# Moving the value loads of a dilated-attention encoder layer between stages, with new SBUF places at its entry

## The chip, the cores and the metric

The kernel runs on all eight cores of one Trainium2 chip. Each core computes 832 rows of output on its own; the cores exchange nothing. The metric is the device time of the slowest core in microseconds; a profiled execution takes one run apart, on its slowest core, here core 3.

## What is computed

One encoder layer over a prompt of 4096 rows and a sample of 2048 rows, width 1024, in float32:

```python
h = rmsnorm(x, norm_g)
q, k, v, g_attn, u, g_four = split(h @ w_in)           # q and k normalised per head
for window, dil in ((128, 1), (512, 4), (2048, 16)):   # 12 heads of 64
    o, lse = dilated_window_attention(q, k, v, rel_bias, window, dil)
attn = sum over the three of softmax(lse) * o          # then times silu(g_attn)
four = real(fft2(u)) @ w_four                          # then times silu(g_four)
y = x + concat(attn, four) @ w_out
```

In the attention each query sees 64 keys on either side, at distances that are multiples of the dilation. A bias on the distance is added to the scores.

## The kernel before

Three functions run one after the other, each with a hand-written order for every engine: `project`, `attention`, `combine`. What one writes for the next goes through scratch tensors in DRAM (`scratch_k`, `scratch_q`, `scratch_v`, `scratch_gate`, `scratch_four`, `scratch_o`). Tiles are placed by a stack: a function's tiles start where those of the function before started, so that a tile of `attention` may lie on one of `project`, and has to wait for its last reader.

`project` multiplies the rows of the window by the weights in 39 jobs and computes the Fourier branch between them. It ends with stores of the last gate rows and of seven tiles of the Fourier branch (L450, L483).

`attention` goes through six pairs of heads. In each pair come three stages, dilation 16, 4 and 1 (d = 0, 1, 2), of four steps each: a step has two units (one in the last step of dilation 1), and a unit is 128 queries of both heads. So there are 72 steps. A step q goes through these operations, which the engines run a few steps apart:

- `score(q)` on TensorE (L1344), queries times keys, into `ps_s`;
- `add_bias(q)` on DVE (L1457), which adds the bias, writes `p`, and the least score into `o`;
- `exponents(q)` on ACT (L1410);
- `turn_p(q)` on TensorE (L1362), transposes into `ps_t`;
- `copy_half(q)`, once on ACT (L1421) and once on DVE (L1469), which writes `p_t`;
- `weigh(q)` on TensorE (L1383), the product with V (`v_low`, `v_high`) into `ps_o`; the first step of a stage waits for the stage's V load;
- `copy_o(q)` on ACT (L1427) or DVE (L1475), into `o`.

TensorE took two steps at a time: two scores, two transposes and two products, in the order turn, score, score, turn, weigh, weigh. POOL packs queries and keys for dilation 16 and 4, reorders keys for dilation 1 (`pack`), builds the bias (`fill_bias`) and splits the output weights in two parts (`split_w_out`).

SP issues all loads and stores in one queue. At the end of each stage it waits until the outputs are copied, stores them (L1215), loads a piece of the output weights (L1177) and the next pair's bias lines of this dilation (L1168), and then the next pair's V of this dilation (L1172), into the only buffer of that dilation. Keys (L1158) follow within the first stage of a pair.

`combine` takes seven tiles of 128 rows: it loads the three outputs (L1544), gates and Fourier rows (L1550, L1551), weighs the three on DVE and ACT (L1675 to L1703, L1630), transposes (L1597), splits into a high and a low part (L1640, L1708), multiplies by the output weights (L1608), adds x and stores. On DVE the shares of tile 1 stand ahead of the split of tile 0.

Of the kernel before, what the change touches and what calls it, by code (L numbers as in the profile page):

```python
# [19 lines left out]
F32R = mybir.dt.float32r  # L20
# [3 lines left out]
P = 128  # L24
# [144 lines left out]
def build(nc, io):  # L169
    core = Core(nc, io)  # L170

    with core.keep, nc.Block() as core.block:
# [6 lines left out]
        core.w_hi, core.w_lo = (core.sb(core.keep, "out_" + n, [P, KC, D], F32R) for n in ("w_hi", "w_lo"))  # L179
        attention(core)  # L180
# [102 lines left out]
def project(core):  # L283
# [29 lines left out]
    with ExitStack() as st:  # L313
# [7 lines left out]
        for c in (1, 2, 0):  # L321
            split_tiles(w_hi, w_lo, "w", c, WIDTH[c])
# [4 lines left out]
        split_tiles(w_hi, w_lo, "w", 3, WIDTH[3])  # L327
        split_tiles(x_hi, x_lo, "x", last, P)
        gain, rel = sb("gain", [P, KC]), sb("rel", [BUCKETS + 1, NH])
# [5 lines left out]
        head_rows = sb("head_rows", [P, 3 * DA])  # L335
# [3 lines left out]
        chan_w = sb("chan_w", [P, 2, 2, P])  # L339
        f_rows = [sb(f"f_rows{i}", [P, U_PIECE]) for i in range(2)]  # L340
# [10 lines left out]
        with ExitStack() as place:  # L351
            stage = [core.sb(place, f"p_stage{i}", [P, IN_PART, BANK]) for i in range(STAGES)]
        with ExitStack() as place:
            f_hi, f_lo = ([core.sb(place, f"p_{n}{i}", [P, U_PIECE], F32R) for i in range(2)] for n in ("f_hi", "f_lo"))
        y_t = core.sb(st, "p_y_t", [P, 2, 2, OWN])
        assert y_t.shape[1] * y_t.shape[2] * y_t.shape[3] <= STAGES * IN_PART * BANK
# [198 lines left out]
        core.products_done = (mm_done[3], JOBS)  # L555
# [549 lines left out]
def attention(core):  # L1105
# [7 lines left out]
    v_in, stored, raw_in, bias_done = ([S(f"{n}{i}") for i in range(n_d)] for n in ("v_in", "stored", "raw_in", "bias_done"))  # L1113
# [9 lines left out]
    with ExitStack() as st:  # L1123
        sb = lambda n, shape, dt=F32: core.sb(st, "a_" + n, shape, dt)
        k_t = sb("k", [P, WIN])
        q_t = [sb(f"q{i}", [P, OWN]) for i in range(2)]
        q_packed = {dil: sb(f"q_packed{dil}", [P, BLOCKS[dil], HD]) for dil in DILS[:2]}
        raw, mask, bias = sb("raw", [P, 2, RAW_W]), sb("mask", [P, BIAS_W]), sb("bias", [P, 2, BIAS_W])
        frames = (LANES, GROUP, FRAMES_1)
        v_low, v_high = [sb("v_low0", [P, frames[0], VW])], [sb("v_high0", [P, frames[0], VW])]  # L1130
# [3 lines left out]
        k_4, k_1 = sb("k_4", [P, 4, KEYS_4]), sb("k_1", [P, KEYS_1])  # L1134
        for d in range(1, n_d):
            o.append(sb(f"o{d}", [P, GROUP, OW]))
            v_low.append(sb(f"v_low{d}", [P, frames[d], VW]))
            v_high.append(sb(f"v_high{d}", [P, frames[d], VW]) if d < n_d - 1 else v_low[d])
        w_raw = [sb(f"w_raw{i}", [P, D // 2]) for i in range(2)]
# [4 lines left out]
        n_loads = [len(value_loads(dram, 0, d, v_low[d], v_high[d])) for d in range(n_d)]  # L1144
# [5 lines left out]
        def _(sp):  # L1150
# [19 lines left out]
            def load_values(pair, d):  # L1170
                for to, have in value_loads(dram, pair, d, v_low[d], v_high[d]):
                    sp.dma_start(to, have).then_inc(v_in[d], 16)  # L1172
# [25 lines left out]
            for d in range(1, n_d):  # L1198
                sp.wait_ge(high_cleared[d], 1)
                load_values(0, d)  # L1200
            for pair in range(PAIRS):
# [8 lines left out]
                for d in range(n_d if pair + 1 < PAIRS else n_d - 1):  # L1210
# [6 lines left out]
                    if k is not None:  # L1217
                        load_w_out(k)
                    if pair + 1 < PAIRS:
                        load_bias(pair + 1, d)  # L1220
                        load_values(pair + 1, d)
# [17 lines left out]
        def _(pool):  # L1239
# [52 lines left out]
            for dil in DILS[:2]:  # L1292
                pool.memset(q_packed[dil][:], 0.0).then_inc(padded, 1)
            pool.wait_ge(padded, 2)
# [3 lines left out]
            pool.memset(v_low[0][:, LANES // 2:, :], 0.0).then_inc(high_cleared[0], 1)  # L1298
            pool.memset(v_high[0][:], 0.0).then_inc(high_cleared[0], 1)
# [5 lines left out]
            pack(0, 0)  # L1305
# [475 lines left out]
```

## Time and profile before

| what | us |
|---|---|
| median of 3 runs (lowest, highest) | 1049.77 (1047.96, 1053.96) |
| the profiled execution | 1057.33 |
| its span on core 3, the slowest | 1055.5 |
| span of core 6, the fastest | 1032.9 |
| TensorE busy in the span | 966.0 (92%) |
| DVE, ACT, POOL busy | 443.2, 440.9, 176.2 |
| share of the DMA engines, first product to 941 | 0.77 |

Projection and Fourier branch run to about 718, attention to about 941, the output to the end. Times are counted from the start of the span. A wait is idle time of an engine just before an instruction, put down to what came last; "issue" is idle time for which the profile shows no reason. The chain of waits is the work that ended last, followed back from the last instruction. A window gives busy time, granted clock of TensorE and share of the 16 DMA engines in a stretch.

### The profile page before, as it was taken

Reading aid. Unit: us, or ns where it says so; the run is one execution under the profiler, and the core shown is the slowest. Engines: PE = TensorE matmul, PEld = TensorE weight load, DVE = VectorE, ACT = ScalarE, POOL = GpSimd, SP = SyncE. Lnnn points to the kernel's source line nnn. Section 1 sums busy time; section 2 is a strip of 40 time slices with the busy share of each in tenths; the row PEclk is TensorE's granted clock in tenths of the full one; section 3 lists DMA queues with packets and bytes.
Section 4 is the critical chain, followed back from the end, with each engine's and each line's share of the span. In section 5 each row is a group of like instructions: output and inputs, shape, how many; then the busy total and the mean of one; then the engine's idle time right before and its main releaser. Section 6 shows DMA issues by size and latency. Waiting matters only on the chain.

```text
span 1055.5 us, 21043 instructions; the slowest of 8 cores (1032.9 to 1055.5 us)
## 1 busy us (share of the span) xinstructions
PE 966.0 (92%) x8506; PEld 816.8 (77%) x8506; DVE 443.2 (42%) x1376; ACT 440.9 (42%) x980; POOL 176.2 (17%) x239
## 2 busy tenths in 40 slices
PE   4999999999999999999889989995988878866998
PEld 3888888888888888888777769984867767755786
DVE  4732313233132322323553332123756746657871
ACT  5532323233223332334465433234766756743330
POOL 0000000000000000000113413325456554520000
PEclk9999999999999999999989999997989989996999
DMA  7676554564644524445877746557788878758742
GB/s 232 182 153 148 123 149 94 153 159 99 175 120 120 133 81 134 128 128 155 220 231 215 216 172 176 141 164 203 204 212 209 204 197 224 184 141 241 228 151 70
DMA packets 131804, 175.93 MB, mean 167 GB/s; under 512 B 12027, under 2 KB 95035, under 8 KB 131708
## 3 DMA queue, kind: packets, MB, share of 16 engines
q1 hardware_dynamic: 124796, 153.62, 54.8%
q0 software_dynamic: 6912, 20.98, 6.8%
q8 instruction: 67, 1.10, 0.5%
q14 instruction: 29, 0.24, 0.1%
HBM read 123.65 MB, written 50.91 MB: 165 GB/s over the span
## 4 chain that ended last, share of the span: by engine, by line
PE 79%; DMA 6%; DVE 6%; issue 4%; ACT 2%; SPq 2%; POOL 1%; ACTq 0%; POOLq 0%; DVEq 0%
PE p_ps L590 50%; PE a_ps_o L1383 7%; PE out_ps_y L1608 5%; PE a_ps_s L1344 5%; PE a_ps_t L1362 4%; DMA p_stage<-w_in 3%; PE p_ps_f L637 3%; PE p_ps_t L607 2%; DVE p_w_lo L941 2%; DVE p_x_lo L891 1%; PE p_ps_f L621 1%; ACT p_x_hi L726 1%; DMA out_o<-scratch_o 1%; DMA scratch_g<-p_g_out 1%; SPq L483 1%
## 5 line engine op out<-in xcount | busy, mean ns | idle before, releaser
L590 PE MATMUL p_ps<-p_w_hi,p_x_hi 128*128 128x512 f32 (+1 forms) x1016 | 371.9, 366 | 18.8 <-DVE p_w_lo L941 17.5
L590 PE MATMUL p_ps<-p_w_lo,p_x_hi 128*128 128x512 f32 (+1 forms) x1016 | 365.0, 359 | 0.0
L590 PE MATMUL p_ps<-p_w_hi,p_x_lo 128*128 128x512 f32 (+1 forms) x1016 | 365.0, 359 | 0.0
L590 PEld LDWEIGHTS p_ps<-p_w_hi,p_x_hi 128*128 128x128 f32 x1016 | 193.9, 191 | 52.9 <-issue 20.0
L590 PEld LDWEIGHTS p_ps<-p_w_hi,p_x_lo 128*128 128x128 f32 x1016 | 193.4, 190 | 29.0
L590 PEld LDWEIGHTS p_ps<-p_w_lo,p_x_hi 128*128 128x128 f32 x1016 | 193.9, 191 | 26.4
L1410 ACT ACTIVATE a_p<-a_p,a_o 128x192 f32<-128x192 f32 (+1 forms) x276 | 102.0, 440 | 39.7 <-DVE a_o L1457 39.6
L904 DVE TENSOR_REDUCE p_sums<-p_head_rows 128x12 f32<-128x768 f32 x30 | 28.6, 953 | 188.0 <-ACT p_head_rows L739 187.8
L739 ACT ACTIVATE p_head_rows<-p_ps 128x512 f32<-128x512 f32 (+1 forms) x58 | 28.4, 490 | 183.7 <-PE p_ps L590 183.7
L891 DVE TENSOR_TENSOR p_x_lo<-p_x_t,p_x_hi 128x1024 fp32r<-128x1024 f32 x39 | 47.7, 1223 | 136.1 <-ACT p_x_hi L726 135.8
L386 POOL DMA_DIRECT2D p_f_rows<-scratch_u x32 | 16.4, 523 | 515.2 <-DMA scratch_u<-p_u 491.7
L781 ACT ACTIVATE p_rows<-p_ps,p_rstd 128x512 f32<-128x512 f32 (+1 forms) x66 | 37.1, 572 | 140.4 <-PE p_ps L590 80.5
L1457 DVE CUSTOM_DVE_ANT_0 a_p<-a_ps_s,a_bias 128x192 f32<-128x192 f32 (+1 forms) x276 | 80.7, 348 | 18.2 <-PE a_ps_s L1344 16.2
L1383 PE MATMUL a_ps_o<-a_v_low,a_p_t 128*64 128x65 f32 x1440 | 74.1, 230 | 0.9 <-issue 0.9
L1469 DVE COPY a_p_t<-a_ps_t 128x512 f32<-128x512 f32 x72 | 48.2, 669 | 62.5 <-PE a_ps_t L1362 55.4
L1362 PE MATMUL a_ps_t<-ident,a_p 64*128 64x64 f32 (+3 forms) x1104 | 53.5, 236 | 17.9 <-issue 10.3
L1362 PEld LDWEIGHTS a_ps_t<-ident,a_p 64*128 64x128 f32 (+2 forms) x1104 | 42.5, 137 | 33.4 <-issue 30.2
L1383 PEld LDWEIGHTS a_ps_o<-a_v_low,a_p_t 128*64 128x64 f32 x1440 | 62.5, 143 | 4.3 <-issue 1.6
L1344 PE MATMUL a_ps_s<-a_k,a_q_packed 64*64 64x180 f32 (+1 forms) x768 | 44.6, 355 | 11.7 <-issue 7.7
L1383 PE MATMUL a_ps_o<-a_v_high,a_p_t 128*64 128x65 f32 x768 | 50.2, 232 | 2.6 <-issue 2.6
L1421 ACT ACTIVATE a_p_t<-a_ps_t 128x512 f32<-128x512 f32 x72 | 41.1, 571 | 26.4 <-PE a_ps_t L1362 21.8
L1280 POOL TENSOR_TENSOR a_bias<-a_mask,a_raw 128x180 f32<-128x180 f32 (+2 forms) x36 | 35.0, 994 | 96.4 <-DMA a_raw<-scratch_line 85.5
(125 smaller groups left out, 1172.1 us busy)
## 6 DMA issues: line engine op xcount, KB each, us to landing
p_x_t<-x_t SPq DMA_DIRECT2D x39, 512.0 KB, 5.6
p_x_rows<-x_rows SPq DMA_DIRECT2D x39, 512.0 KB, 6.7
p_stage<-w_in SPq DMA_DIRECT2D x20, 512.0 KB, 7.9
a_k<-scratch_k SPq DMA_DIRECT2D x24, 360.0 KB, 7.4
scratch_k<-p_head_rows SPq DMA_DIRECT2D x22, 384.0 KB, 3.6
out_o<-scratch_o SPq DMA_DIRECT2D x21, 396.0 KB, 6.7
scratch_g<-p_g_out POOLq DMA_DIRECT2D x32, 256.0 KB, 3.4
a_v_low<-scratch_v SPq DMA_DIRECT2D x12, 520.0 KB
```

The source lines that it names most:

```text
L590: ins = pe.matmul(bank(c, j)[:, 0:WIDTH[c]], a[s][:, k, :], b[c][:, k, :], start=(k == 0 and n == 0), stop=(k == KC - 1 and n == 2))
L781: act.activation(out, have, ACT.Silu if is_own(j) else ACT.Copy, scale=rstd[j % 2][:, NH:]).then_inc(taken[c], 1)
L891: dve.tensor_tensor(x_lo[s][:].rearrange("p k n -> p (k n)"), x_t[s][:], x_hi[s][:].bitcast(F32).rearrange("p k n -> p (k n)"), ALU.subtra ...
L1280: ins = pool.tensor_tensor(bias[:, e, at].rearrange("p (m n) -> p m n", n=n), past, have, ALU.add)
L1344: ins = pe.matmul(ps_s[q % 2][e][half * HD:(half + 1) * HD, 2 * P * i:2 * P * i + u.w], query, u.keys(k_t[rows], k_4[rows], k_1[rows], hal ...
L1362: ins = pe.transpose(ps_t[half][0:keys.stop - keys.start, at:at + HD], p[q % RING][rows, i, e, keys], core.ident[rows, rows])
L1383: ins = pe.matmul(ps_o[q % 2][cols, i * VW + e * (HD + 1):i * VW + (e + 1) * (HD + 1)], p_t[half][q % TURNED][:, part, i, e, :], values[d] ...
L1410: ins = act.activation(at, at, ACT.Exp, bias=o[d][:, u.u, LOW_AT + e:LOW_AT + e + 1], scale=-1.0)
L1421: act.activation(p_t[0][q % TURNED][:, :, 0:n].rearrange("p t i e c -> p t (i e c)"), ps_t[0][:].rearrange("p (t c) -> p t c", t=2)[:, :, ...
L1457: dve.tensor_tensor_reduce(p[q % RING][:, i, e, PAD:PAD + u.w], ps_s[q % 2][e][:, 2 * P * i:2 * P * i + u.w], bias[:, e, u.bias_at:u.bias_ ...
L1469: dve.tensor_copy(p_t[1][q % TURNED][:, :, 0:n].rearrange("p t i e c -> p t (i e c)"), ps_t[1][:].rearrange("p (t c) -> p t c", t=2)[:, :, ...
L1608: ins = pe.matmul(ps_y[2 * s + c][:], a[s][:, k, :], b[:, k, c * BANK:(c + 1) * BANK], start=(k == 0 and n == 0), stop=(k == KC - 1 and n ...
```

## The change

1. V of dilation 4 gets two buffers, one for even and one for odd pairs. It is loaded a pair ahead, at the end of the stage of dilation 1; in pair 0 also at the end of dilation 4, for pair 1.
2. V of dilation 16 for the next pair is issued at the end of the stage of dilation 4, not of dilation 16. V of dilation 1 keeps its place, behind V of 4.
3. Of the first output tile, the rows of pairs 0 to 4 are loaded in the last pair at the end of dilation 16, into a tile `first_o` that lives from before `attention`; the rows of pair 5 follow when they are stored. The first tile's gates come behind them.
4. The tiles of `project` and `attention` are placed anew, so that `p_t` and the packed queries of dilation 4 lie on tiles that are free earlier. ACT's and DVE's first copies no longer wait for the last stores of `project`; DVE waits for them at the first bias of dilation 4. POOL packs for dilation 4 before those stores land. DVE's first clearing waits for the last Fourier mix in place of the last product.
5. TensorE, ACT and DVE go step by step: turn(q+1), score(q+3), weigh(q).

```diff
@@ -177,6 +177,8 @@
         core.w_hi, core.w_lo = (core.sb(core.keep, "out_" + n, [P, KC, D], F32R) for n in ("w_hi", "w_lo"))
+        core.first_o = core.sb(core.keep, "out_o0", [P, len(DILS), PAIRS, OW])
+        core.first_in = core.sem("first_in")
         attention(core)
...
-        core.products_done = (mm_done[3], JOBS)
+        core.mixes_done = (mix_done, OWN_TILES)
...
+        q_packed, w_raw = {4: sb("q_packed4", [P, BLOCKS[4], HD])}, [sb("w_raw0", [P, D // 2])]
+        gap = sb("gap", [P, 2 * KC * WIDTH[3] - n_d * PAIRS * OW - BLOCKS[4] * HD - D // 2])
...
+            if d == 1:
+                v_low.append([sb(f"v_low{d}{i}", [P, frames[d], VW]) for i in range(2)])
+                v_high.append([sb(f"v_high{d}{i}", [P, frames[d], VW]) for i in range(2)])
...
             for d in range(1, n_d):
-                sp.wait_ge(high_cleared[d], 1)
+                sp.wait_ge(high_cleared[d], 2 if d == 1 else 1)
                 load_values(0, d)
...
+            def load_first_tile(d):
+                if d:
+                    sp.wait_ge(stored[0], 16 * n_stores[0] * PAIRS)
+                    load_first_outputs(0, slice(PAIRS - 1, PAIRS))
+                    return
+                for i in range(n_d):
+                    sp.wait_ge(stored[i], 16 * n_stores[i] * (PAIRS - 1))
+                    load_first_outputs(i, slice(0, PAIRS - 1))
...
                     if pair + 1 < PAIRS:
                         load_bias(pair + 1, d)
-                        load_values(pair + 1, d)
+                    if d == 1 and pair + 1 < PAIRS:
+                        load_values(pair + 1, 0)
+                    if d == 1 and pair == 0:
+                        load_values(1, 1)
+                    if d == 2 and pair + 2 < PAIRS:
+                        load_values(pair + 2, 1)
+                    if d == 2 and pair + 1 < PAIRS:
+                        load_values(pair + 1, 2)
...
-            for j in range(STEPS // 2):
-                turn_p(2 * j + 1)
-                for h in range(2):
-                    if here(2 * j + 3 + h):
-                        score(2 * j + 3 + h)
-                if here(2 * j + 2):
-                    turn_p(2 * j + 2)
-                for h in range(2):
-                    weigh(2 * j + h)
+            for q in range(STEPS):
+                if here(q + 1):
+                    turn_p(q + 1)
+                if here(q + 3):
+                    score(q + 3)
+                weigh(q)
...
             def copy_half(q):
                 n = len(units[q])
                 act.wait_ge(p_turned, q + 1)
-                if q == 0:
-                    for rows_stored, count in (core.queries_stored, *core.rows_stored):
-                        act.wait_ge(rows_stored, count)
...
+                if q == GROUP_STEPS:
+                    for rows_stored, count in (core.queries_stored, *core.rows_stored):
+                        dve.wait_ge(rows_stored, count)
                 dve.wait_ge(scored, q + 1)
...
+            core.store_last(0)
+            sp.wait_ge(*core.outputs_stored[1])
+            core.load_first_outputs(1, slice(PAIRS - 1, PAIRS))
+            sp.wait_ge(*core.last_stored[0])
+            core.load_first_outputs(2, slice(PAIRS - 1, PAIRS))
             sp.wait_ge(*core.scored)
+            sp.wait_ge(*core.w_split)
             load_gates(0, 0)
```

Three places in the engines' order, before and after. First SP, from the end of dilation 16 in a pair to its V loads of dilation 4 (a row is line, kind, what is written from what, partitions x elements). Before:

```order
L1215 DMA scratch_o<-a_o 52x1056 x2
L1177 DMA a_w_raw<-w_out 128x512
L1168 DMA a_raw<-scratch_line 64x2x180 x2
L1172 DMA a_v_low<-scratch_v 128x1040
L1172 DMA a_v_high<-scratch_v 52x1040
L1172 DMA a_v_low<-scratch_v 64x1040
L1172 DMA a_v_high<-scratch_v 116x1040
L1215 DMA scratch_o<-a_o 104x2x528
L1177 DMA a_w_raw<-w_out 128x512
L1168 DMA a_raw<-scratch_line 64x2x192 x2
L1172 DMA a_v_low<-scratch_v 128x2x520
L1172 DMA a_v_high<-scratch_v 104x2x520
```

After, the same stretch:

```order
L1239 DMA scratch_o<-a_o 52x1056 x2
L1188 DMA a_w_raw<-w_out 128x512
L1179 DMA a_raw<-scratch_line 64x2x180 x2
L1239 DMA scratch_o<-a_o 104x2x528
L1188 DMA a_w_raw<-w_out 128x512
L1179 DMA a_raw<-scratch_line 64x2x192 x2
L1183 DMA a_v_low<-scratch_v 128x1040
L1183 DMA a_v_high<-scratch_v 52x1040
L1183 DMA a_v_low<-scratch_v 64x1040
L1183 DMA a_v_high<-scratch_v 116x1040
```

V of dilation 16 (rows of 1040) has moved behind the bias of dilation 4, where V of dilation 4 (2x520) stood.

Second POOL, at the entry of attention, after it has packed the queries of dilation 16 for pair 0. Before:

```order
L1258 COPY a_q_packed<-a_q 128x2x2x52 x4
L1308 MEMSET a_v_high 128x1040
L1309 MEMSET a_v_low 128x130
L1262 COPY a_k<-a_k 128x1440
L1266 COPY a_q_packed<-a_q 128x256
```

After:

```order
L1291 COPY a_q_packed<-a_q 128x2x2x52 x4
L1340 MEMSET a_q_packed 128x1024
L1295 COPY a_k<-a_k 128x1440
L1299 COPY a_q_packed<-a_q 128x256
L1299 COPY a_q_packed<-a_q 128x4x40
```

The clearing of V, which waits for the last stores of `project`, stood ahead of the packing for dilation 4 and now stands behind it.

Third SP, from the last pair's store of dilation 4 into `combine`. Before:

```order
L1215 DMA scratch_o<-a_o 104x2x528
L1537 UNCONDITIONAL_BRANCH
L1550 DMA out_gate<-scratch_gate 128x1024
L1551 DMA out_four<-scratch_four 128x256
L1227 DMA scratch_o<-a_o 128x2x132
L1544 DMA out_o<-scratch_o 128x6x132 x3
```

After:

```order
L1239 DMA scratch_o<-a_o 104x2x528
L1213 DMA out_o<-scratch_o 128x132
L1566 UNCONDITIONAL_BRANCH
L1260 DMA scratch_o<-a_o 128x2x132
L1213 DMA out_o<-scratch_o 128x132 x2
L1579 DMA out_gate<-scratch_gate 128x1024
```

Of the first tile only three loads of one pair's rows are left behind the last store, and its gates come after them.

## Rows read from the trace of the kernel before

**Rows 1.** The page: span.

```profile
span 1055.5 us, 21043 instructions; the slowest of 8 cores (1032.9 to 1055.5 us)
```

**Rows 2.** Waits of TensorE, 650 to 1056: us in total, times, longest.

```profile
PE a_ps_s L1344 <- issue: 13.7, 8, 3.7
PE a_ps_t L1362 <- issue: 10.3, 6, 3.2
...
PE a_ps_o L1383 <- issue: 3.5, 3, 2.1
```

**Rows 3.** Timeline of ACT and TensorE at the entry: start, duration, instruction, idle before.

```profile
720.12 4.14 ACT L1410 ACTIVATE a_p<-a_p,a_o 128x180 f32<-128x180 f32 x12 [0.35 <-DVE a_o L1457]
728.83 0.60 ACT L1421 ACTIVATE a_p_t<-a_ps_t 128x512 f32<-128x512 f32 x1 [4.57 <-DMA scratch_gate<-p_rows]
...
729.72 1.12 PE L1362 MATMUL a_ps_t<-ident,a_p 64*128 64x64 f32 x16 [7.22 <-DVE a_p_t L1469]
...
734.46 1.56 PE L1344 MATMUL a_ps_s<-a_k,a_q_packed 64*64 64x192 f32 x16 [2.22 <-POOL a_q_packed L1266]
```

**Rows 4.** The chain that ended last: start, duration, work and count of its records.

```profile
737.07 3.66 PE a_ps_o L1383 x64
...
747.64 0.65 PE a_ps_t L1362 x16
748.29 2.02 PE a_ps_o L1383 x64
750.95 1.46 PE a_ps_s L1344 x32
...
764.80 3.20 issue
...
826.07 2.02 PE a_ps_o L1383 x64
...
839.10 2.02 PE a_ps_o L1383 x64
```

**Rows 5.** Timeline of SP's issues, core 3, end of pair 2 and pair 3.

```profile
832.28 0.59 SPq L1172 DMA_DIRECT2D a_v_low<-scratch_v  x1
...
854.78 0.58 SPq L1172 DMA_DIRECT2D a_v_low<-scratch_v  x1
...
869.00 0.31 SPq L1215 DMA_DIRECT2D scratch_o<-a_o  x1
```

**Rows 6.** Windows, core 3: length, busy times PE to POOL, granted clock, DMA share, GB/s.

```profile
768.00:772.00 4.00, 4.00 (x61) 2.97 (x62) 1.84 (x9) 1.81 (x5) 3.60 (x4) 0.57 0.92 158
...
865.00:867.00 2.00, 2.00 (x38) 1.88 (x38) 1.07 (x4) 1.16 (x4) 2.00 (x3) 0.50 0.26 100
```

**Rows 7.** Timeline of SP's issues, core 6, pair 3.

```profile
841.39 0.86 SPq L1172 DMA_DIRECT2D a_v_low<-scratch_v  x1
...
855.50 0.31 SPq L1215 DMA_DIRECT2D scratch_o<-a_o  x1
```

**Rows 8.** A window on core 6, as above.

```profile
852.00:853.00 1.00, 1.00 (x20) 0.88 (x18) 0.77 (x2) 0.74 (x2) 1.00 (x1) 0.50 0.23 83
```

**Rows 9.** DMA, 737 to 941: rate; then an issue: count, size, us to landing.

```profile
DMA packets 26425, 40.03 MB, mean 196 GB/s; under 512 B 2105, under 2 KB 15049, under 8 KB 26378
...
a_v_low<-scratch_v SPq DMA_DIRECT2D x5, 455.0 KB, 7.3
```

**Rows 10.** Timeline at the start of the output: SP, DVE and TensorE.

```profile
940.95 2.60 SPq L1544 DMA_DIRECT2D out_o<-scratch_o  x3
...
949.86 0.17 DVE L1675 TENSOR_TENSOR out_least<-out_o 128x12 f32<-128x12 f32 x1 [8.83 <-DMA out_o<-scratch_o]
...
957.68 0.17 DVE L1675 TENSOR_TENSOR out_least<-out_o 128x12 f32<-128x12 f32 x1 [0.66 <-DMA out_o<-scratch_o]
...
961.13 0.77 PE L1608 MATMUL out_ps_y<-out_w_hi,out_m_hi 128*128 128x512 f32 x1 [2.09 <-DVE out_m_lo L1708]
...
990.20 0.79 PE L1608 MATMUL out_ps_y<-out_w_hi,out_m_hi 128*128 128x512 f32 x1 [2.42 <-DVE out_m_lo L1708]
```

More of the change, by code:

```diff
@@ L326, in project @@
         second = sb("second", [P, RADIX, 2 * NJ])
-        split_tiles(w_hi, w_lo, "w", 3, WIDTH[3])
         split_tiles(x_hi, x_lo, "x", last, P)
+        with ExitStack() as place:
+            stage = [core.sb(place, f"p_stage{i}", [P, IN_PART, BANK]) for i in range(STAGES)]
+        with ExitStack() as place:
+            f_hi, f_lo = ([core.sb(place, f"p_{n}{i}", [P, U_PIECE], F32R) for i in range(2)] for n in ("f_hi", "f_lo"))
+        y_t = sb("y_t", [P, 2, 2, OWN])
+        rest = sb("rest", [P, STAGES * IN_PART * BANK - 4 * OWN])
+        chan_w, f_rows = sb("chan_w", [P, 2, 2, P]), [None, sb("f_rows1", [P, U_PIECE])]
+        head_rows = sb("head_rows", [P, 3 * DA])
         gain, rel = sb("gain", [P, KC]), sb("rel", [BUCKETS + 1, NH])
@@ L1112, in attention @@
         [S(f"packed{i}") for i in range(len(DILS))])
-    v_in, stored, raw_in, bias_done = ([S(f"{n}{i}") for i in range(n_d)] for n in ("v_in", "stored", "raw_in", "bias_done"))
+    stored, raw_in, bias_done = ([S(f"{n}{i}") for i in range(n_d)] for n in ("stored", "raw_in", "bias_done"))
+    v_in = [two(f"v_in{i}") for i in range(n_d)]
     tail_copied = S("tail_copied")
@@ L1432, in _ @@
             copy_half(0)
-            for j in range(STEPS // 2):
-                if j:
-                    copy_o(2 * j - 1)
-                for h in range(2):
-                    if here(2 * j + 1 + h):
-                        copy_half(2 * j + 1 + h)
-                    if here(2 * j + 3 + h):
-                        exponents(2 * j + 3 + h)
+            for q in range(STEPS):
+                if q and q % 2 == 0:
+                    copy_o(q - 1)
+                if here(q + 1):
+                    copy_half(q + 1)
+                if here(q + 3):
+                    exponents(q + 3)
             copy_o(STEPS - 1)
@@ L1486, in _ @@
             copy_half(0)
[L1487 to L1495 removed]
+            for q in range(STEPS):
+                if q and q % 2 == 1:
+                    copy_o(q - 1)
+                if here(q + 1):
+                    copy_half(q + 1)
+                if here(q + 3):
+                    add_bias(q + 3)
 def combine(core):
@@ L1521, in combine @@
         w_hi, w_lo = core.w_hi, core.w_lo
-        o = [sb(f"o{i}", [P, n_d, PAIRS, OW]) for i in range(2)]
+        o = [core.first_o, sb("o1", [P, n_d, PAIRS, OW])]
         gate = [sb(f"gate{i}", [P, D]) for i in range(2)]
```

95 lines of the change are left out of this document (43 added, 52 removed).

## The prediction

> **What bounds the kernel now.** The execution taken apart spans 1055.5 us [rows 1] and took 1057.33 us with what lies around the span; the median of the runs shown is 1049.77 us. I make every sum as a difference on that execution and carry it to the median.
>
> I read the waits of TensorE first. After the projection, 27.5 us of its idle time carry the label "issue" before scores, transposes and products with values [rows 2]: the engine had nothing to wait for that the profile shows. Next the timeline at the entry of attention [rows 3]: the second group of transposes waits 7.22 us, until ACT's first copy of a transposed block, which itself waited for the projection's last gate rows to be stored; then the first score of dilation 4 waits 2.22 us for POOL's packing. Third the chain [rows 4]. Where nothing stalls, two steps of attention are 2.02 (values) + 2 x 0.65 (transposes) + 1.46 us (scores) = 4.78 us, and from 747.64 to 752.41 they follow one another without a gap. So TensorE is the bound of a step, and a step is 2.39 us. Whatever comes on top of that is stall. So the question for each edit is what TensorE then waits for.
>
> **Entry (new SBUF homes).** The copy that waited for the stores [rows 3] waits no longer; the wait for the stores now stands on DVE in front of the first bias of dilation 4, behind it DVE's later copies. POOL's packing for dilation 4 no longer stands behind the stores either. What is late next: ACT's exponentials, 12 in 4.14 us from 720.12, so 0.345 us each. DVE's clearing now waits for the last Fourier mix rather than the last product, which I put at 0.5 us; the exponentials then end at 724.8, the copy (0.60) at 725.4, transposes and one score (0.65 + 0.73) at 726.8. So the first product with values starts near 727 where it started at 737.07 [rows 4]: 10 us at full clock. Before, the transposes at 729.72 took 1.12 and the first two products 3.66 us against 2.02, so TensorE ran at half clock there; if half of it stays, 6.5 us is left. I take **-8.5**, ends -6 and -10. The stores land at 728.8 and the first bias of dilation 4 is due about then, so the moved wait costs nothing; POOL's second clearing (the second V buffer, about 1 us) delays pair 0's V of 4 by as much, to land near 738, when it is due.
>
> **Order of steps.** TensorE issues the same transposes, scores and products, now one step at a time; ACT's order is the same, one copy of DVE moves forward. ACT needs 4 x 0.345 + 0.60 + about 0.2 = 2.2 us a step against TensorE's 2.39, so I cost it at nothing. That cover is thin; without it each tenth of a microsecond a step is 7 us over 72 steps (below).
>
> **V of dilation 16 issued a stage later.** Before, it was issued when dilation 16's output was stored, two stages ahead of its use. Now it stands where V of dilation 4 stood. I place both ends from rows. The last product of dilation 4 in pair 2 ends at 826.07 + 2.02 = 828.09 [rows 4], and the first V load that follows was issued at 832.28 [rows 5]: **4.2 us** for copying the outputs, their store, a weight load and two bias loads, all of which stay in front. The next pair's first product starts at 839.10 [rows 4], 11.0 us after 828.09, without a stall. The new order does one group of transposes and one score less ahead of it (0.65 + 0.73), so it is due after **9.6 us**. In between is only 5.4 us for the load to land.
>
> How long does it take to land? It is four loads, 128, 52, 64 and 116 partitions of 4160 bytes, 1.5 MB. In pair 3, core 3 issues it from 854.78, and what SP issues next comes at 869.00 [rows 5]; between 865 and 867 the DMA share still is 0.26 [rows 6]. So it took over 12.2 us, with keys ahead of it in the queue. On core 6, the fastest, it is issued from 841.39 and nothing follows until 855.50 [rows 7], and between 852 and 853 the share still is 0.23 [rows 8]: over 11.6 us. The nearest low end is a load of 455 KB that landed after 7.3 us [rows 9]; the high end is 14.2, the start of SP's next work at 869.00. In its new place no keys lie ahead of it, so I take **12 us**, nearest to its own rows.
>
> A share of 0.26 is about four of 16 engines, so the end of this load does not run on the whole array. The Trainium skill (DMA: Bandwidth & Descriptors, "Why a DMA increments its semaphore by 16 and not by 1") says that a load uses the largest number of engines up to 16 that divides its outer dimension: 116 partitions go to four. By that rule the tail is 29 rows on each of four engines in a quiet stretch too, and +28 below stands; the mean rate alone would make it +5.5, a rival below. The trace agrees with the rule, as far as 0.26 tells.
>
> So TensorE stands at the first product of each of pairs 1 to 5 for 4.2 + 12 - 9.6 = 6.6 us, 33 us in all. Some of that it lost before: the "issue" gap of 3.20 us at 764.80 [rows 4] lies in the same stretch, and with about half a microsecond in each other pair I take off 5. **+28**; ends +5.5 (7.5 us) and +39 (14.2 us). After a gap of that length TensorE runs slow: after the one that ended at 768.00 the granted clock was 0.57 of full for 4 us [rows 6], mostly the 1.2 GHz level, so 1.7 us are lost. Five such: **+8.5**.
>
> **V of dilation 4 a pair ahead, two buffers.** Same bytes; it moves from the stage that V of 16 now takes into the next pair's first stage, where it has a pair to land. Of itself nothing. But dilation 4's stage loses V of 16 and keeps only the end of the keys, and TensorE's "issue" gaps lay mostly in the two stages where loads are thick. Of 27.5 us of such gaps [rows 2] some 22 remain after the 5 taken above. No row tells how many go; ends 0 and all 22, with their five slow stretches of 1.7 us. I take half: -11 - 4 = **-15**.
>
> **First output tile.** Five sixths of its rows, 1 MB, load in the last pair, where no V is loaded, which costs nothing. But the tile's gate rows (0.6 MB), issued earlier before, now stand behind the last stores. Before, its first work began at 949.86 after loads issued from 940.95 [rows 10]; now I expect 947. The second tile's rows, at 957.68, gate the first output product at 961.13 just the same, because DVE and ACT take tile 1's shares before they split tile 0, and those loads gain only what 0.35 MB takes, under 2 us. The 2.42 us wait at 990.20 follows the third tile's loads, behind them in the queue. **-2**, ends 0 and -4.
>
> **Sum.** -8.5 + 28 + 8.5 - 15 - 2 = +11: 1068 us on the execution shown, **1061 us** on the median.
>
> **Rivals.**
> - *The load lands by its bytes.* 1.5 MB at the 196 GB/s of the stage [rows 9] is 7.5 us; TensorE then waits 2.1 us a pair, +5.5 in place of +28: 1038 us. For it: the stage it moves to is quieter. Against: both cores' rows [rows 6, 8].
> - *The wait swallows the gaps.* With TensorE standing for 6.6 us a pair, the queue empties, and all 22 us and their slow stretches go: 15 us less, 1046 us. This is the other side of the forecast: it is decided where the two later stages of pairs 1 to 4 keep under 3 us of gaps each, for then the load's wait is paid with them. For it: pair 0, after its entry wait, runs gap-free at 747.64 to 752.41 [rows 4]. Against: the keys and V of 4 then come together in the first stage.
> - *The gaps stay.* They carry no releaser [rows 2], so nothing shows that they hang on loads; if they don't, none goes: +15, 1076 us. Beside it stands a page of the Trainium skill (Runtime: NRT & Kernel Launch, "Instruction fetch mechanics"): crossing from one block of instructions to the next is mostly hidden. By that rule the gaps would not be fetches that loads delay; no row here decides it.
> - *The entry does not do what it says*, since DVE stands before dilation 4's bias until the stores land: each microsecond that they land after 729 is lost again, at most the 8.5: 1069 us. Or ACT becomes the bound of a step, 7 us for 0.1 us a step.
>
> **How the numbers follow.** Forecast 0.52; load by its bytes 0.12; gaps swallowed 0.17; gaps stay 0.12; entry or ACT 0.07. Its own spread is some 10 us. The range 1043 to 1077 reaches to the second and third rival and leaves out the first. A measurement of this kernel tells about 0.5% (5 us) from no change. Slower by more: the forecast mostly (0.45), the third and fourth rivals (0.19), little of the second: 0.66. Within: 0.15, from the forecast's low edge and the second rival. Faster: the first rival and half of the second, 0.19.
>
> **What would show it.** A wait of 5 to 8 us at the first product of pairs 1 to 5, ended by the V load (or called issue), with a granted clock of 0.5 after it; the first product with values at 726 to 730; fewer "issue" gaps in dilation 4's stage; the first output tile's first DVE work some 9 us after the last product or less. I am wrong if V of 16 lands within 6 us of its issue, or if the time from the first product to the first output tile's work is no longer than the 213 us of before (737.07 to 949.86).

## The result and the profile after

The changed kernel takes 1072.83 us (median of four executions, 1071.75 to 1074.27). Its ratio to the kernel before is 1.0202, interval 1.0157 to 1.0246: slower by 2%, 23 us on the median, where 11 were forecast; the range ended at 1077. The page of the profiled execution (1072.02 us, core 7):

```profile
span 1070.2 us, 21046 instructions; the slowest of 8 cores (1057.4 to 1070.2 us)
```

The waits of TensorE on that core, from 650 on (us in total, times, longest):

```profile
PE a_ps_o L1421 <- DMA a_v_high<-scratch_v: 42.2, 5, 9.1
PE out_ps_t L1625 <- DVE out_mix L1736: 12.4, 1, 12.4
...
PE a_ps_o L1421 <- issue: 3.2, 3, 1.6
PE a_ps_t L1400 <- ACT a_p_t L1453: 1.4, 1, 1.4
```

Against [rows 2] two things have changed. Five waits for V of dilation 16 have come, and the "issue" gaps before scores, transposes and products are down from 27.5 us to 3.2. One of the five waits, in the chain of work that ended last (start, duration, work and count of its records):

```profile
797.02 0.32 SPq L1239
...
797.87 1.64 SPq L1179
...
800.20 0.58 SPq L1183
...
803.61 10.84 DMA a_v_high<-scratch_v
...
814.49 2.00 PE a_ps_o L1421 x32
816.50 1.04 PE a_ps_t L1400 x11
817.54 1.49 PE a_ps_s L1382 x16
...
820.93 0.81 PE a_ps_s L1382 x16
821.74 1.08 PE a_ps_o L1421 x32
822.82 0.65 PE a_ps_t L1400 x16
823.47 0.81 PE a_ps_s L1382 x16
```

SP issues the store, the weights and the bias, then V from 800.20. The load's last piece lands after 10.84 us, and only then does the first product of pair 2 start. That product takes 2.00 us and at full clock 1.08. From 820.93 on nothing stalls, and a step is 0.81 + 1.08 + 0.65 = 2.54 us. In [rows 4] two steps were 4.78, so 2.39 each. The wait itself in TensorE's timeline (start, duration, instruction, idle before), and the window behind it (columns as in [rows 6]):

```profile
814.49 0.49 PE L1421 MATMUL a_ps_o<-a_v_low,a_p_t 128*64 128x65 f32 x4 [8.34 <-DMA a_v_high<-scratch_v]
```

```profile
814.50:818.50 4.00, 4.00 (x63) 3.52 (x64) 1.12 (x2) 0.60 (x1) 0.71 (x1) 0.50 1.09 250
```

The granted clock is 0.50, the 1.2 GHz level, for the first 4 us after the wait. Over the five waits of all eight cores it is 0.53 on the mean of these 4 us (0.50 to 0.64). The entry, answering to [rows 3], in the timeline of ACT and TensorE:

```profile
723.01 4.48 ACT L1445 ACTIVATE a_p<-a_p,a_o 128x180 f32<-128x180 f32 x12 [0.90 <-DVE a_o L1491]
...
727.40 0.57 ACT L1453 ACTIVATE a_p_t<-a_ps_t 128x512 f32<-128x512 f32 x1
728.07 1.11 PE L1400 MATMUL a_ps_t<-ident,a_p 64*128 64x64 f32 x16 [1.43 <-ACT a_p_t L1453]
```

The copy follows the exponentials at once, and 7.22 us of TensorE's idle time have become 1.43. The end, answering to [rows 10]: the last product with values, the first tile's first DVE work, and the first output product.

```profile
959.29 1.10 PE L1421 MATMUL a_ps_o<-a_v_low,a_p_t 128*64 128x65 f32 x32
...
962.73 0.17 DVE L1706 TENSOR_TENSOR out_least<-out_o 128x12 f32<-128x12 f32 x1 [2.33 <-DMA out_o<-scratch_o]
...
976.40 0.77 PE L1636 MATMUL out_ps_y<-out_w_hi,out_m_hi 128*128 128x512 f32 x1 [1.65 <-DVE out_m_lo L1741]
```

On core 3 before, the last product ended at 941.0. On the mean of the eight cores, that first DVE work came 8.3 us after the last product before and comes 3.1 us after it now, the first output product 19.1 and 16.8.

One core of one execution scatters by several us, so I add up TensorE's records over all eight cores of the two profiled executions. A stall is idle time over 0.3 us between the first and the last product with values; TensorE's own time is what is left of that stretch.

| mean of 8 cores, us | before | after | difference |
|---|---|---|---|
| first product with values | 736.8 | 727.2 | -9.6 |
| waits at the first products of pairs 1 to 5 | 0 | 40.2 | +40.2 |
| other stalls in attention | 22.6 | 3.5 | -19.1 |
| TensorE's own time in attention | 171.6 | 184.8 | +13.2 |
| last product with values to the end | 111.8 | 110.4 | -1.4 |
| end | 1042.7 | 1066.1 | +23.4 |

An execution in which the granted clock of some cores is lowered throughout is longer whatever the kernel, so the means below leave such cores out, and the spans the whole half of the chip.

### The profile page after: what moved, and what is told of

Read it like the earlier page. It is cut to its first block and busy times, and to the rows that moved or that the text cites. A ratio compares the mean times of both kernels' runs of the same rounds, so it can differ in the third digit from the quotient of the medians.

```text
span 1070.2 us, 21046 instructions; the slowest of 8 cores (1057.4 to 1070.2 us)
## 1 busy us (share of the span) xinstructions
PE 969.8 (91%) x8506; PEld 814.2 (76%) x8506; DVE 446.7 (42%) x1376; ACT 439.6 (41%) x980; POOL 177.5 (17%) x240
## 5 line engine op out<-in xcount | busy, mean ns | idle before, releaser
L1421 PE MATMUL a_ps_o<-a_v_low,a_p_t 128*64 128x65 f32 x1440 | 81.0, 235 | 43.6 <-DMA a_v_high<-scratch_v 42.2
L1421 PEld LDWEIGHTS a_ps_o<-a_v_low,a_p_t 128*64 128x64 f32 x1440 | 64.9, 145 | 64.3 <-DMA a_v_high<-scratch_v 43.9
L1500 DVE COPY a_p_t<-a_ps_t 128x512 f32<-128x512 f32 x72 | 48.2, 669 | 26.8 <-PE a_ps_t L1400 26.2
L1421 PE MATMUL a_ps_o<-a_v_high,a_p_t 128*64 128x65 f32 x768 | 53.6, 237 | 1.8 <-issue 1.8
L1400 PE MATMUL a_ps_t<-ident,a_p 64*128 64x64 f32 (+2 forms) x1104 | 52.8, 237 | 1.4 <-ACT a_p_t L1453 1.4
L1636 PE MATMUL out_ps_y<-out_w_hi,out_m_hi 128*128 128x512 f32 x112 | 45.7, 408 | 5.4 <-DVE out_m_lo L1741 5.4
L944 DVE SCALAR_TENSOR_TENSOR p_w_lo<-p_stage,p_gain,p_w_hi 128x512 fp32r<-128x512 f32 (+1 forms) x64 | 39.9, 678 | 23.7 <-ACT p_w_hi L793 23.5
```

The lines of the kernel that those rows point to most:

```text
L944: ins = dve.scalar_tensor_tensor(w_lo[c][:, k, :], stage[n % STAGES][:, i, 0:WIDTH[c]], gain[:, k:k + 1], w_hi[c][:, k, :].bitcast(F32), A ...
L1400: ins = pe.transpose(ps_t[half][0:keys.stop - keys.start, at:at + HD], p[q % RING][rows, i, e, keys], core.ident[rows, rows])
L1421: ins = pe.matmul(ps_o[q % 2][cols, i * VW + e * (HD + 1):i * VW + (e + 1) * (HD + 1)], p_t[half][q % TURNED][:, part, i, e, :], values[d] ...
L1500: dve.tensor_copy(p_t[1][q % TURNED][:, :, 0:n].rearrange("p t i e c -> p t (i e c)"), ps_t[1][:].rearrange("p (t c) -> p t c", t=2)[:, :, ...
L1636: ins = pe.matmul(ps_y[2 * s + c][:], a[s][:, k, :], b[:, k, c * BANK:(c + 1) * BANK], start=(k == 0 and n == 0), stop=(k == KC - 1 and n ...
```

## The experiments

All kernels in one table. The ratio is that of the whole time to the kernel before, with its interval. The span is the mean over cores in all timed executions, 0.5 to 1.1 us uncertain, but some 2 us for no_values, old_entry_waits and entry_end_steps, of which only 8 to 16 cores' spans count. First product, waits, other stalls and own time are those of the profiled execution: eight cores, but six in v16_early, old_entry_waits, entry_end_steps and entry_end_paced, and two in entry_end_paced_steps. The last four kernels were timed on another chip, where the span of the kernel before is 1040.9; their spans stand against that, and their ratios are wide or missing.

| kernel | ratio | span | first product | waits | other stalls | own time |
|---|---|---|---|---|---|---|
| before | 1 | 1044.3 | 736.8 | 0 | 22.6 | 171.6 |
| after | 1.0202 (1.0157 to 1.0246) | 1064.6 | 727.2 | 40.2 | 3.5 | 184.8 |
| v16_early | 0.9952 (0.9899 to 1.0004) | 1038.6 | 728.0 | 0.4 | 18.0 | 182.2 |
| two_steps | 1.0152 (1.0065 to 1.0238) | 1058.8 | 730.6 | 32.8 | 12.5 | 173.5 |
| rows_112_4 | 1.0144 (1.0071 to 1.0217) | 1059.4 | 727.5 | 25.3 | 8.2 | 186.6 |
| v16_early_two_steps | 0.9979 (0.9943 to 1.0015) | 1041.9 | 730.0 | 0 | 26.2 | 173.7 |
| steps_alone | 0.9970 (0.9939 to 1.0002) | 1040.4 | 733.1 | 0 | 15.1 | 179.9 |
| no_values | 0.9843 (0.9752 to 0.9934) | 1027.4 | 735.0 | 0 | 12.6 | 167.0 |
| entry_and_end | 0.9919 (0.9889 to 0.9949) | 1039.0 | 729.9 | 0 | 28.4 | 173.2 |
| entry_end_112_4 | 1.0007 (0.9977 to 1.0037) | 1044.4 | 728.8 | 0 | 30.5 | 175.3 |
| old_entry_waits | none | 1065.6 | 731.0 | 40.1 | 2.0 | 183.7 |
| entry_end_steps | none | 1030.0 | 726.1 | 0 | 14.5 | 178.8 |
| entry_end_paced | 0.9906 (0.9698 to 1.0114) | 1035.7 | 729.1 | 0 | 23.0 | 172.2 |
| entry_end_paced_steps | 0.9931 (0.9866 to 0.9996) | 1032.6 | 726.0 | 0 | 17.7 | 182.3 |

**V of dilation 16 issued early again** (v16_early), on the changed kernel:

```diff
-                    if d == 1 and pair + 1 < PAIRS:
+                    if d == 0 and pair + 1 < PAIRS:
                         load_values(pair + 1, 0)
```

> The changed kernel with one line undone: V of dilation 16 for the next pair is issued at the end of dilation 16 again. Theory (the late issue is the loss): the five waits at the first product, 40 us on the mean of the cores, go, and with them about 9 us of slow clock; what it then costs hangs on the instruction gaps, which were 22.6 us before and 3.5 us after. If they went because TensorE stood still so long that its instructions came in ahead, they come back, some 20 us and 5 of clock: about 1049 us. If they went because loads were moved out of dilation 4's stage, half come back: 1036. If they went because of the step-by-step order, which is slower, none comes back: 1024. Rival (the load is not what is late; TensorE would stand there for keys or bias just the same): 1065 or more.

Waits of TensorE in attention, core 3:

```profile
PE a_ps_o L1421 <- issue: 9.7, 8, 2.2
PE a_ps_t L1400 <- issue: 8.3, 5, 3.9
...
PE a_ps_s L1382 <- issue: 3.0, 1, 3.0
PE a_ps_o L1421 <- DMA a_v_high<-scratch_v: 0.6, 2, 0.5
```

The waits are gone (0.4 us of 40 on the mean), and the gaps are back, 18 us on the mean. The span falls by 26.0 us, and the ratio of 0.9952 undoes the whole loss. So, with the new loops, the late issue is the loss; of the three cases the first is nearest, with most of the gaps back. By stage (dilation 16, 4, 1) the stalls of the six pairs are 10.6, 8.8 and 3.2 us before, 3.8, 9.8 and 4.4 here, and 1.7, 1.8 and 0.1 after: in the first stage it is the order of steps that took most of them, in the other two the late V of 16. This run alone does not tell whether TensorE's standing still took them or, in dilation 4's stage, the load that left it; the next run and the table of packets below tell more.

**Two steps at a time again** (two_steps): the three loops over steps of TensorE, ACT and DVE as before. On TensorE:

```diff
-            for q in range(STEPS):
-                if here(q + 1):
-                    turn_p(q + 1)
-                if here(q + 3):
-                    score(q + 3)
-                weigh(q)
+            for j in range(STEPS // 2):
+                turn_p(2 * j + 1)
+                for h in range(2):
+                    if here(2 * j + 3 + h):
+                        score(2 * j + 3 + h)
+                if here(2 * j + 2):
+                    turn_p(2 * j + 2)
+                for h in range(2):
+                    weigh(2 * j + h)
```

> The changed kernel with the old order on TensorE, ACT and DVE, two steps at a time; all else as changed. Theory (a step done alone costs TensorE more): the trace of the changed kernel shows 2.54 us a step where it was 2.39, 0.65 + 0.81 + 1.08; 72 x 0.15 = 10.6 us go, and the wait for V of dilation 16 stays at about 8 us a pair: 1062 us. Rival (the longer step is ACT's or DVE's, as the matter of the loads is): the step stays 2.5 us and the time 1070 to 1073.

Waits of TensorE in attention, core 7:

```profile
PE a_ps_o L1421 <- DMA a_v_high<-scratch_v: 33.5, 5, 8.5
PE a_ps_o L1421 <- issue: 4.9, 4, 2.0
PE a_ps_s L1382 <- issue: 3.7, 4, 2.2
```

TensorE's own time falls by 11.3 us, as the theory has it. The time falls by less (span -5.8): the first product starts 3.4 us later, and 9 us of other stalls come in, while the five waits lose 7. They are 6.55 us each in place of 8.04, because the old order does one more group of transposes and one more score ahead of the first product of a pair: that product is due 11.95 us after dilation 4's last product, with the new loops after 10.36.

**The load of 116 partitions cut** (rows_112_4):

```diff
-                (...), (v_high[0:WJ - HD, last, :], rows[HD:WJ, last, :])]
+                (...), (v_high[0:WJ - HD - 4, last, :], rows[HD:WJ - 4, last, :]),
+                (v_high[WJ - HD - 4:WJ - HD, last, :], rows[WJ - 4:WJ, last, :])]
```

> The changed kernel with V of 16's last load of 116 partitions cut in two, 112 and 4; same bytes, one DMA more a pair. Theory (the end of this load runs on four engines): in the trace of the changed kernel its packets of 4160 bytes go at 23 a microsecond and 170 ns each, so on four engines, for the last 5 to 6 us; the load then lands some 5 us earlier, the wait is about 3 us a pair in place of 8, and the time 1047 to 1050 us; the instruction gaps may come back with the shorter wait, up to 15 us more. Rival (the engines are all busy there, the share in this stretch is 0.8 to 1.0, so bytes set it): it lands at most 2 us earlier, 1063 to 1070 us.

Waits of TensorE in attention, core 1:

```profile
PE a_ps_o L1422 <- DMA a_v_high<-scratch_v: 24.5, 5, 5.6
...
PE a_ps_o L1422 <- issue: 3.9, 4, 2.4
```

From the first to the last packet, V of 16 takes 8.3 us in place of 11.6 on the mean, and a wait is 5.1 us in place of 8.0. So the end on four engines costs 3 us a pair, not 5; why no more is won was not tried. Of 15 us of waits won, 4.7 come back as other stalls and 1.8 as own time; the span falls by 5.2, and the time is in the rival's range, though the load does end earlier, as the theory had it.

**Both undone** (v16_early_two_steps: the first two edits together).

> Both undone: V of 16 issued at dilation 16's end, and two steps at a time. What is left of the change is the entry, V of dilation 4 a pair ahead in two buffers, and the first output tile. Theory: the entry's 9.6 us and the end's 1.4 us stay won, 1039 us if the instruction gaps are those of before; less by what V of 4's new place takes off them, down to 1025. Rival (the gaps follow the loads in the first stage, where V of 4 and the keys now come together): more gaps than before, 1045 or more.

Stalls are 26.2 us, more than the 22.6 of before, and the time is that of before within its interval. The rival is right: what the entry wins is lost again. With this run the late V of 16 can be priced with the old loops too: from here to two_steps the span rises by 16.9 us, where with the new loops (v16_early to after) it rises by 26.0. The stalls by stage go from 11.7, 12.4 and 2.2 to 3.7, 5.2 and 3.6. The loads of the first stage are the same in both, so there it is the long wait ahead of it that takes the stalls; in dilation 4's stage, which V of 16 left, the thinner load may have its share.

**The order of steps alone** (steps_alone: the kernel before with the new loops).

> The kernel before with the step-by-step order on TensorE, ACT and DVE, and nothing else of the change. Theory (a step alone costs TensorE 0.15 us, but the instructions come in at a rate of their own, so that part of it is taken out of the gaps): TensorE's time in attention without stalls rises from 172 by 10 us, the gaps fall from 22.6 to 12 to 18, the time rises by 0 to 8 us. Rival (gaps and steps add up): the gaps stay at 22, +10 us.

Waits of TensorE in attention, core 0:

```profile
PE a_ps_o L1383 <- issue: 7.5, 7, 2.0
...
PE a_ps_t L1362 <- issue: 5.2, 3, 3.3
PE a_ps_s L1344 <- issue: 3.3, 4, 1.6
```

TensorE's own time rises by 8.3 us and the stalls fall by 7.5; the first product starts 3.7 us earlier. Part of both is a shift: one group of transposes and one score that stood ahead of the first product now stand behind it (4320 matmuls from the first to the last product in place of 4288), 1.5 us at full clock and 2.5 at the lower level. In sum the time is the same or 0.3% less. Own time and stalls trade here, they do not add.

**V left out for pairs 1 to 5** (no_values), on the kernel before:

```diff
                         load_bias(pair + 1, d)
-                        load_values(pair + 1, d)
...
-                    pe.wait_ge(v_in[d], 16 * n_loads[d] * (pair_of(q) + 1))
+                    pe.wait_ge(v_in[d], 16 * n_loads[d])
```

> The kernel before, with V loaded for the first pair alone: the loads for pairs 1 to 5 are left out, and every pair is weighed with the first pair's V. TensorE's instructions and their order are those of before. Theory (the instruction gaps are fetches that the loads hold up): with some 13 MB less to load, the gaps between the first and last product fall from 22.6 us on the mean of the cores to under 8, and the time by 15 to 20 us. Rival (TensorE runs through its instructions faster than they are brought, whatever else is loaded): 18 us or more of gaps stay, and the time within 6 us of before.

The stalls fall to 12.6 us, between the two expectations, and the span by 16.9. Of what is left, 7.8 us lie in the first stage of pairs 1 to 4, in which the keys still come; that the keys are why was not tried. So loads hold TensorE's instructions up, and V is near half of it. The instruction queue's packets of 16 KB say the same. I counted a packet as late when TensorE stood still for 0.8 to 5 us as it ended, or began to within 0.2 us behind its end. Before, 62 of the 81 stalls of that length on the eight cores hold such an end, 139 us of 181 us of stalls, and TensorE starts again 1.42 us after it (1.28 to 1.54 in the middle eight tenths):

| share of the DMA engines in the 2 us ahead of the packet | before: packets, late | no_values | entry_and_end | after |
|---|---|---|---|---|
| under 0.50 | 51, 0% | 109, 0% | 39, 3% | 86, 0% |
| 0.50 to 0.75 | 33, 12% | 44, 5% | 47, 17% | 48, 0% |
| 0.75 to 0.95 | 122, 17% | 81, 12% | 115, 28% | 71, 0% |
| over 0.95 | 64, 58% | 38, 61% | 71, 51% | 67, 13% |

The last column answers a question of the prediction. After the change as many packets as before come behind a share over 0.95, but few of them late: loads as thick as before no longer made TensorE stand still. That fits instructions that had come in ahead while it waited for V.

**Entry and end alone** (entry_and_end): the changed kernel with the old order of steps and every V load at its old place.

```diff
-                    if d == 1 and pair + 1 < PAIRS:
-                        load_values(pair + 1, 0)
-                    if d == 1 and pair == 0:
-                        load_values(1, 1)
-                    if d == 2 and pair + 2 < PAIRS:
-                        load_values(pair + 2, 1)
-                    if d == 2 and pair + 1 < PAIRS:
-                        load_values(pair + 1, 2)
+                    if pair + 1 < PAIRS:
+                        load_values(pair + 1, d)
```

> The changed kernel with old order of steps and all V loads issued where they were before, each at the end of its own stage; the new homes at the entry and the first output tile's loads stay. Theory (entry and end are won for themselves): the first product with values starts 7 to 10 us earlier and the gaps are the 22.6 of before, so 8 to 11 us less than before. Rival (what the entry wins comes back as gaps in attention, as in the run with both undone, where attention took 199.9 us against 194.2): no more than 3 us less than before.

The chain in pair 0, core 0:

```profile
735.97 2.02 PE a_ps_o L1415 x64
...
742.16 0.88 issue
...
747.97 1.62 issue
...
754.38 1.56 issue
...
760.89 3.46 issue
```

The first product starts 6.9 us earlier, but pair 0, which had 0.8 us of stalls before, now has 5.5 on the mean, and attention as a whole has 28.4. The ratio of 0.9919 is 8.5 us, as the theory had it, and under that of both kernels, by 0.8% against the one before; the span is 5.3 us less. So the gaps are the rival's, but they take back a part of the gain and not all. Against both undone it differs in the place of V of 4 alone: loading that a pair ahead costs 2.9 us of span, though the intervals of the two ratios overlap a little.

**The same with the cut load** (entry_end_112_4: the cut above added).

> The same with V of 16's load of 116 partitions cut into 112 and 4. If the long end of that load on four engines is what holds up instruction fetches in the next stage, the gaps of that stage fall by half, some 5 us on the mean of the cores. If only the bytes count, or the gaps have nothing to do with the loads, the same as without the cut within 2 us.

Neither: stalls rise to 30.5 us and the span by 5.4. Where nobody waits for the load, its end on four engines does no harm that the cut takes away.

**The old waits at the entry** (old_entry_waits): on the changed kernel, the waits for the last stores in front of ACT's and DVE's first copy are added again.

> The changed kernel with the old waits at its entry added again: ACT's and DVE's first copies wait for the last stores of the projection. Theory (the entry's gain of 9.6 us is won there, since the long waits for V leave few gaps that could take it back): the first product with values starts 7 to 10 us later and the time rises by as much, to 1080 us. Rival (what TensorE wins there comes back as instruction gaps in pair 0, as in the run with entry and end alone): the time rises by less than 3 us.

The first product starts 3.8 us later than on the same six cores after, which end 2.2 us later; the span, of eight cores, stands 24.7 us over that of before on its own chip, against 20.3. So these waits are worth 2 to 4 us, with 2 us of doubt, nearer to the rival than to the theory. The rest of the 9.6 comes from elsewhere at the entry: steps_alone has 3.7 of it with no new home, most of that by the shift named there.

**Entry, end and steps** (entry_end_steps: entry_and_end with the new loops).

> The changed kernel with every V load back where it was issued before; entry, first output tile and the step-by-step order stay. Theory (a slower step takes gaps away, about 7 us of 10, as in the run with the step order alone): gaps near 20 us in attention, 1.5 to 3 us more than with entry and end alone: 1048 to 1051. Rival (the step order helps, as the ratio of 0.997 of the run with it alone would allow): 1042 to 1045.

Stalls are 14.5 us, half of those with the old loops, and the span, of twelve cores, is 10.9 us under the kernel before on that chip: the rival's side, and the best span of the kernels that compute the layer. It is some 2 us uncertain and has no ratio beside it, so I call it the likeliest best version and no more.

**Paced loads** (entry_end_paced, entry_end_paced_steps): on entry_and_end, without and with the new loops:

```diff
                 for i in range(KEY_PARTS):
+                    if pair and i:
+                        sp.wait_ge(pv_done, (pair - 1) * PAIR_STEPS + 1 + i)
...
+                    if pair and i:
+                        sp.wait_ge(pv_done, (pair - 1) * PAIR_STEPS + (d + 1) * GROUP_STEPS + i)
                     sp.dma_start(to, have).then_inc(v_in[d][pair % 2], 16)
```

> Entry and first output tile of the change with the old order of steps and places of V's loads, but the four loads of the keys, and those of each V, are issued one a step (each after the next product with values) in place of all at once. Same bytes, same number of loads. Theory (an instruction fetch comes late where the DMA engines are full: of the fetches in attention before, 58% came late where the share in the 2 us ahead was over 0.95, and none where it was under 0.5): with the bursts spread the gaps fall from 28 us to under 20 on the mean of the cores, the time by 8 us or more against entry and end alone. Rival (the mean load of 0.8 counts, not its bursts): gaps within 3 us of 28, the time the same. Third: a load that is spread lands too late and a wait at the first product of a stage appears.

> The same with the step-by-step order. Theory: gaps under 12 us, TensorE's own time 10 us longer; within 4 us of the run with paced loads alone. Rival (bursts do not count): as with entry, end and steps, unpaced.

Stalls fall from 28.4 to 23.0 us with the old loops, short of the 20 expected, and no wait at a first product appears. With the new loops they are 17.7, on two cores, no better than the 14.5 without pacing. Spans are 5.2 and 8.3 under before, so pacing wins nothing that shows. It leaves as many packets behind a share over 0.95 (76 in place of 71), 41% late.

## Why the prediction came out as it did

The direction was right, and so was the wait for V of 16 as what decides it; the sum was half of what came. Against the first table: waits +40.2 us for 33 foretold, own time +13.2 for 4.5, other stalls -19.1 for -16, first product -9.6 for -8.5, end -1.4 for -2. So the 12 us that lack are the waits (7.2) and the own time (8.7), less 3.6 from the rest. The kernels form a ladder in which each step changes one thing; its spans add up to the whole:

| step | foretold, us | span, us | ratio, % |
|---|---|---|---|
| entry and end (before to entry_and_end) | -8.5 - 2 | -5.3 | -0.8 |
| V of 4 a pair ahead (to v16_early_two_steps) | 0 of itself | +2.9 | +0.6 |
| order of steps (to v16_early) | 0 | -3.3 | -0.3 |
| V of 16 a stage later (to after), gaps and clock included | 28 + 8.5 - 15 = +21.5 | +26.0 | +2.5 |
| sum | +11 | +20.3 | +2.0 |

What a rung costs hangs on where it stands. The order of steps takes 3.3 us off while V of 16 comes early and adds 5.8 once it comes late (two_steps to after); the late V costs 16.9 us with the old loops and 26.0 with the new. Some 9 of the 20 us belong to the two edits together, and 7.4 of them are longer waits: the new order asks for V 1.6 us earlier in each of five pairs.

- **Entry, -8.5.** The first product started at 727.2, as forecast, and "the moved wait costs nothing" held. Two things failed. The new homes gave 6.9 us of it (entry_and_end); the rest comes with the order of steps, which moved 1.5 to 2.5 us of work behind the first product and did not save it. And it was booked as won: in entry_and_end, a TensorE that starts earlier runs into late instructions in pair 0, from 0.8 us of stalls to 5.5. In the changed kernel, where pair 0 has 1.0, the waits for the stores that were removed are worth 2 to 4 us.
- **Order of steps, "I cost it at nothing".** ACT did keep up, but the cost was TensorE's own: after a group of scores the next group starts 0.25 us behind the last score, after transposes or products 0.15. In pairs there are four such changes in two steps, singly six; that is the 0.15 us a step, 10.8 us in 72. Each group taken at the median of its kind at full clock, the own time is 159.6 us before and 171.7 after, the shifted groups included. The rows that I used (1.46 for two scores, 0.65, 2.02) held it, since 0.73 was never a measured single score. Yet alone it cost no time, because stalls fell by as much; with V of 16 late it cost 5.8 us of span.
- **V of 16, 6.6 us a pair.** It was 8.0. The issue came 4.45 us after dilation 4's last product (4.2 foretold), the load landed 13.2 us later (12), the product started 0.8 us after that (nothing), and it was due after 10.4 us rather than 9.6, by the longer steps: 4.45 + 13.2 + 0.8 - 10.4 = 8.05. Landed means here that its last packet ended. The mis-sized terms are the landing and the start behind it. On core 7 the mean share of the DMA engines from 801 to 814 is 0.81, and on core 3 before, from 855 to 867, where the 12 was read, it was 0.65; that the busier engines are why the load took longer is argued, not tried.
- **The end of the load on four engines.** From 808 to 812 on core 7, 23 of its packets of 4160 bytes ran a microsecond at about 170 ns each, 3.9 engines; cut into 112 and 4, the load was 3.3 us shorter. By the rule of the Trainium skill ("DMA: Bandwidth & Descriptors", "Why a DMA increments its semaphore by 16 and not by 1") 116 partitions go to four engines. The trace agrees.
- **Gaps, -15 of relief, and the 5 taken off the waits.** In gaps that was 16 us foretold, 19.1 measured. The size was near, but by luck: half of the gaps was a choice that no row decided, and the reason given, thinner loads in dilation 4's stage, is at most a part. The rival that the wait swallows the gaps is nearest to what happened, as 3.5 us are left; some 5 of the 19 went with the order of steps (22.6 to 18.0 in v16_early). It did not end at 1046 us, because the wait and the steps cost more than it allowed. V of 4's new place gave 2.2 us of relief at most (28.4 to 26.2).
- **What the gaps are.** Out of 62 of the 81 gaps of 0.8 to 5 us TensorE started some 1.4 us after a 16 KB packet of its instructions had ended, and without V's loads 10.0 of 22.6 us went (no_values). The Trainium skill ("Runtime: NRT & Kernel Launch", "Instruction fetch mechanics") says that crossing from one block to the next is mostly hidden; here 22.6 us of 194 were not, and the measurement decides. The rival that the gaps stay falls.
- **Slow clock, +8.5 and -4.** Groups at a lowered clock took 7.3 us more than their median at full clock before and 11.9 after: +4.6, as foretold. With the 12.1 of the steps that is more than the 13.2 of own time; the other 3.5 us went with the stalls, most of it from groups that a stall had broken in two (3.6 us over their median before, 1.2 after).
- **End, -2.** It was -1.4: the first tile's work starts 5.2 us earlier behind the last product, the first output product 2.3.

## What to carry to other kernels

Follow a moved load to its first user and count the time between issue and use in the new order; one load issued a stage late cost 26 us here, 17 with the old order of steps, more than all that the other edits won. An edit that costs nothing alone may ask for that load earlier, so price two edits together too. Where an engine is short of instructions, its stalls and its own time trade: a gain at one place comes back as stalls at the next, so test an edit in the kernel as a whole before booking it. A step split into smaller groups is costed by single groups, not by half of a double one.

## What the runs showed of the hardware that was not expected

- TensorE's instructions came late by the load of the DMA engines: 58% of the 16 KB packets were late behind a share over 0.95, none of 51 under 0.50, and without V's loads the stalls fell from 22.6 to 12.6 us. The share is not all: behind the long waits of the changed kernel 13% of 67 were late over 0.95. TensorE started again about 1.4 us after the late packet ended.
- From the last matmul of a group to the first of the next, start to start at full clock, TensorE took 0.15 us, after scores 0.25, against 0.03 to 0.04 on the mean within a group.
- Spreading a load over more engines made the kernel slower where nobody waited for it: 0.9919 became 1.0007. Why was not tried.
